# Hyena mixer between a fused backbone's FFN halves: tables loaded in another place, first transposes between the last input blocks, evictions ahead of a weight split, first and last pointwise pass in halves

**Profiler page.** How to read it: one execution, slowest core, us unless ns; L and a number is a source line. 1 busy time by engine, 2 the same in 40 slices (tenths; PEclk the granted TensorE clock), 3 DMA queues, 4 the chain that set the end, 5 groups by cost and what they waited for, 6 DMA issues and landing times.

```text
span 1987.2 us, 25026 instructions
## 1 busy us (share of the span) xinstructions
PE 1944.0 (98%) x9586; PEld 1580.2 (80%) x9586; DVE 1214.4 (61%) x1608; ACT 658.4 (33%) x676; POOL 85.6 (4%) x169
## 2 busy tenths in 40 slices
PE   8999999999999999999999999999999999899998
PEld 3688888877876778888888788888877768599998
DVE  6876766568658848676754877323264337765445
ACT  5632222233231133212222421222243347444343
POOL 0001010000000000100100000000000000000000
PEclk9899999999999999999999999999999999999999
DMA  9356555332230014555544255222312223044553
GB/s 350 127 179 207 178 203 180 137 106 85 84 121 1 34 59 166 198 186 194 198 141 148 101 195 193 103 105 93 132 64 81 78 85 117 33 147 172 190 176 121
DMA packets 48321, 271.64 MB, mean 137 GB/s; under 512 B 5380, under 2 KB 6148, under 8 KB 24840
## 3 DMA queue, kind: packets, MB, share of 16 engines
q1 hardware_dynamic: 28536, 194.30, 27.6%
q0 software_dynamic: 19728, 76.55, 11.4%
HBM read 269.79 MB, written 1.05 MB: 136 GB/s over the span
## 4 chain that ended last, share of the span: by engine, by line
PE 92%; DVE 5%; ACT 2%; issue 1%; DMA 0%; DVEq 0%; ACTq 0%; SPq 0%
PE ps L1435 25%; PE ps L1436 25%; PE ps L1437 25%; PE ps L1762 2%; PE ps L1843 1%; PE ps L1752 1%; PE ps L1464 1%; PE ps L1465 1%; PE ps L1470 1%; PE ps L1467 1%; PE ps L1934 1%; PE ps L1805 1%; PE ps L1428 1%; PE ps L1478 1%; PE ps L1474 1%; PE ps L1682 1%
## 5 line engine op out<-in xcount | busy, mean ns | idle before, releaser
L1435 PE MATMUL ps<-act_hi,w_hi 128*128 128x512 f32 (+1 forms) x2560 | 919.9, 359 | 7.5 <-DVE w_lo L807 4.7
L1436 PE MATMUL ps<-act_lo,w_hi 128*128 128x512 f32 (+1 forms) x2560 | 916.8, 358 | 0.0
L1437 PE MATMUL ps<-act_hi,w_lo 128*128 128x512 f32 (+1 forms) x2560 | 916.7, 358 | 0.0
L807 DVE TENSOR_TENSOR w_lo<-w_raw,w_hi 128x2048 fp32r<-128x2048 f32 x167 | 382.5, 2290 | 472.4 <-ACT w_hi L414 472.4
L1435 PEld LDWEIGHTS ps<-act_hi,w_hi 128*128 128x128 f32 x2560 | 483.9, 189 | 83.6 <-issue 5.6
L1436 PEld LDWEIGHTS ps<-act_lo,w_hi 128*128 128x128 f32 x2560 | 484.1, 189 | 70.5 <-issue 0.5
L1437 PEld LDWEIGHTS ps<-act_hi,w_lo 128*128 128x128 f32 x2560 | 484.1, 189 | 70.6
L414 ACT ACTIVATE w_hi<-w_raw 128x2048 fp32r<-128x2048 f32 x172 | 329.2, 1914 | 621.2 <-PE ps L1437 597.0
L834 DVE SCALAR_TENSOR_TENSOR ada_w<-ada_w,cond_bc 128x1024 f32<-128x1024 f32 x128 | 156.0, 1218 | 0.0
L834 DVE SCALAR_TENSOR_TENSOR ada_prod<-ada_w,cond_bc 128x1024 f32<-128x1024 f32 x128 | 155.9, 1218 | 0.0
L463 ACT ACTIVATE silu_g<-ps 128x1024 f32<-128x1024 f32 (+1 forms) x44 | 40.4, 919 | 294.7 <-PE ps L1437 294.7
(11 more groups left out here) (229 smaller groups left out, 1337.5 us busy)
## 6 DMA issues: line engine op xcount, KB each, us to landing
w_raw<-w_stream_dram SPq DMA_DIRECT2D x172, 1024.0 KB, 4.7
ada_w<-ada_rows_dram POOLq DMA_DIRECT2D x128, 512.0 KB, 3.7
ada_raw<-ada_stream_dram POOLq DMA_DIRECT2D x4, 1024.0 KB, 12.2
ada_in<-ada_stream_dram POOLq DMA_DIRECT2D x4, 1024.0 KB, 15.7
bd<-bd_dram SPq DMA_DIRECT2D x4, 768.0 KB, 6.5
edecay<-log_decay_dram SPq DMA_DIRECT2D x4, 512.0 KB, 9.9
h<-tokens_dram SPq DMA_DIRECT2D x1, 2048.0 KB, 12.3
wg<-wg_dram SPq DMA_DIRECT2D x3, 512.0 KB, 4.4
```

Source lines behind the costliest of these rows:

```text
L807: dve.tensor_tensor(w_lo[:, g % 2, :], w_raw[:, g % 2, :], w_hi[:, g % 2, :].bitcast(F32), ALU.subtract).then_inc(w_lo_done, 1)
L1435: pe.matmul(out, wh, xh, start=start, stop=False)
L1436: pe.matmul(out, wh, xl, start=False, stop=False)
L1437: return pe.matmul(out, wl, xh, start=False, stop=stop)
```

**Old kernel.**

- median of 3 runs (lowest to highest): 1992.23 us (1989.78 to 1994.12)
- profiled execution: own time, span: 1989.16 us, 1987.2 us
- mean granted TensorE clock: 0.988
- PE busy: 1944.0 us (98%)
- DVE busy: 1214.4 us (61%)
- ACT busy: 658.4 us (33%)
- chain that ended last, by engine: PE 92%, DVE 5%, ACT 2%, issue 1%
- inverse transforms (L1762 PE): x256, 61.4 us busy, 7.6 us idle before

**Computes.**

```python
def long_conv(z, k_freq, skip):
    n = z.shape[1]
    zf = jnp.fft.rfft(z, n=2 * n, axis=1)
    y = jnp.fft.irfft(zf * k_freq[None], n=2 * n, axis=1)[:, :n]
    return y + z * skip.astype(jnp.float32)

def hyena_mixer(u, w_in, b_in, conv_w, conv_b, ..., skip, w_out, b_out):
    n = u.shape[1]
    proj = conv_centred(u @ w_in + b_in, conv_w, conv_b).astype(jnp.float32)
    x1, x2, v = jnp.split(proj, 3, axis=-1)
    k = hyena_filters(...)
    k_freq = jnp.fft.rfft(k, axis=1)
    z = x1 * long_conv(v, k_freq[0], skip[0])
    z = x2 * long_conv(z, k_freq[1], skip[1])
    return z.astype(u.dtype) @ w_out + b_out
```

**Change tried.** The tables of the transform (`dft_h`, `dft_i`) move from the place of `act_lo` to that of `ada_w`, the buffers of the modulation rows, and are loaded once the 52 rows of the first FFN are used; the queue of the other rows waits for the last inverse. The transposes of stages 0 and 1 go between input blocks 10 and 11, into two pairs of PSUM banks. ScalarE evicts the transposes of stage 0 ahead of block 11's outputs and those of stage 1 right after them, and splits weight block 46 in stage 2 instead of ahead of both; VectorE makes the low part of it behind the first two input splits of the output product. forward(0) takes its even half first. The pointwise passes of stages 0 and 7 go in two halves, each of which releases half of the inverse. A few small matmuls (`keep_warm`) are put in.

```diff
--- before.py
+++ after.py
@@ -49,6 +49,7 @@
 ADA_PAIRS = 4
 ADA_FIRST = 16
 ADA_TILES = 144 - ADA_FIRST
+ADA_FFN = 52
 ALLC, CTXC, LATC = slice(0, TOK), slice(0, CTX), slice(CTX, TOK)
 SEQS = ((slice(0, CTX), 0), (slice(CTX, TOK), 1))
 
@@ -156,8 +157,8 @@
         kst = over("kst", [P, 2, 4, D], kst_at)
         hyp = scratch
         pad = over("pad", [P, 2, 2, 258], tmp_at)
-        dft_h = over("dft_h", [P, 2, 2, P], act_at + 24576)
-        dft_i = over("dft_i", [P, 2, 2, 256], act_at + 28672)
+        dft_h = over("dft_h", [P, 2, 2, P], ada_at + 8192)
+        dft_i = over("dft_i", [P, 2, 2, 256], ada_at + 10240)
         zt = over("zt", [P, 2, 2, 512], act_at)
         zf = over("zf", [P, 2, 4, 512], act_at + 8192)
         pwa = over("pwa", [P, 2, 512], tmp_at)
@@ -218,6 +219,7 @@
         f_pe, f_act, f_dve = sem("filter_pe"), sem("filter_act"), sem("filter_dve")
         pad_zero, pad_ready, conv_step = sem("pad_zero"), sem("pad_ready"), sem("conv_step")
         t_done, t_evac, fwd_done, fwd_evac = sem("t_done"), sem("t_evac"), sem("fwd_done"), sem("fwd_evac")
+        pw_half = sem("pw_half")
         pw_done, inv_done, z_done, hy_step = sem("pw_done"), sem("inv_done"), sem("z_done"), sem("hy_step")
         comb_step = sem("comb_step")
         k_skip, k_folded, odd_ready = sem("k_skip"), sem("k_folded"), sem("odd_ready")
@@ -254,6 +256,10 @@
         def rb_bank(n):
 
             return 6 if n else 4
+
+        def turn_bank(st):
+
+            return 4 if st == 1 else 6
 
         def inv_bank(st):
 
@@ -326,13 +332,11 @@
             filter_unit(3)
             load_w(0)
             load_w(1)
-            load_pairs(2, 22)
-            load_w(46)
-
-            sp.wait_ge(w_used, G_HYOUT)
+            load_pairs(2, 18)
+            sp.wait_ge(adaw_used, 2 * ADA_FFN)
             sp.dma_start(dft_h[:], dram["dft_f"]).then_inc(s_dft, 16)
             sp.dma_start(dft_i[:], dram["dft_i"]).then_inc(s_dft, 16)
-            load_w(47)
+            load_pairs(38, 5)
             load_w(48)
 
             sp.wait_ge(pw_done, 8)
@@ -377,12 +381,17 @@
                            dram["cond_rows"].to_broadcast([P, 2 * D])).then_inc(cond_loaded, 16)
             for s in range(2):
                 pool.dma_start(ada_w[:, s], dram["ada_rows"][s]).then_inc(adaw_loaded[s], 16)
-            with pool.Fori(1, ADA_TILES // 2) as q:
-                for s in range(2):
-                    pool.wait_ge(adaw_used, 4 * q - 2 + 2 * s)
-                    pool.dma_start(ada_w[:, s],
-                                   dram["ada_rows"][bass.ds(2 * q + s, 1)].rearrange("a p k -> (a p) k")
-                                   ).then_inc(adaw_loaded[s], 16)
+            def ada_rows(first, end):
+                with pool.Fori(first, end) as q:
+                    for s in range(2):
+                        pool.wait_ge(adaw_used, 4 * q - 2 + 2 * s)
+                        pool.dma_start(ada_w[:, s],
+                                       dram["ada_rows"][bass.ds(2 * q + s, 1)].rearrange("a p k -> (a p) k")
+                                       ).then_inc(adaw_loaded[s], 16)
+
+            ada_rows(1, ADA_FFN // 2)
+            pool.wait_ge(inv_done, 8)
+            ada_rows(ADA_FFN // 2, ADA_TILES // 2)
 
 
             pool.wait_ge(s_mask, 16)
@@ -625,23 +634,36 @@
                     act.activation(pad[:, t, :, 1:257],
                                    ps[:, 2 * (j % 2) + t, :].rearrange("p (s n) -> p s n", s=2), ACT.Identity,
                                    bias=vec[:, bass.ds(at["hy_b_in"] + tile + 4 * i, 1)]).then_inc(pad_ready, 1)
-                split_w(G_HYIN + j + 2, i)
-
-            hy_in(0)
-            hy_in(1)
-            with act.Fori(0, 5) as i:
-                hy_in(2, i)
-                hy_in(3, i)
-            for st in range(8):
+                if j < 11:
+                    split_w(G_HYIN + j + 2, i)
+
+            def turned_in(st):
+
                 act.wait_ge(t_done, st + 1)
                 if st >= 2:
                     act.wait_ge(fwd_done, 2 * st - 2)
-                act.activation(zt[:, st % 2], ps[:, 6:8, :], ACT.Copy).then_inc(t_evac, 1)
-                act.wait_ge(fwd_done, 2 * st + 1)
+                act.activation(zt[:, st % 2], ps[:, turn_bank(st):turn_bank(st) + 2, :], ACT.Copy).then_inc(t_evac, 1)
+
+            hy_in(0)
+            hy_in(1)
+            with act.Fori(0, 4) as i:
+                hy_in(2, i)
+                hy_in(3, i)
+            hy_in(10)
+            act.wait_ge(w_used, G_HYIN + 12)
+            turned_in(0)
+            hy_in(11)
+            turned_in(1)
+            for st in range(8):
+                if st >= 2:
+                    turned_in(st)
+                act.wait_ge(fwd_done, 2 * st + (1 if st else 2))
                 if st >= 2:
                     act.wait_ge(inv_done, st - 1)
                 act.activation(zf[:, (st + 1) % 2].rearrange("p (a t) n -> p a t n", t=2)[:, :, 1], ps[:, 2:4, :],
                                ACT.Copy).then_inc(odd_ready, 1)
+                if st == 2:
+                    split_w(G_HYOUT + 1)
             first, rest = out_proj(1, ALLC, lambda b, i: hyp[:, 2 * b:2 * b + 2, :],
                                    lambda e, b: e.wait_ge(z_done, 7))
             first()
@@ -1160,7 +1182,7 @@
                     conv(dst, t, at["hy_conv_w"], 24, at["hy_conv_b"], tile, i, 4, conv_step)
                     if tile == 0:
                         split_w(G_HYIN + 2)
-                if j > 0:
+                if 0 < j < 11:
                     split_w(G_HYIN + j + 2, i)
 
             steps = [0]
@@ -1187,9 +1209,11 @@
                     ins = dve.tensor_scalar(h[:, m, c], h[:, m, c], gb[:, m, cd:cd + 1], None, ALU.add)
             own(ins)
             hy_in(1)
-            with dve.Fori(0, 5) as i:
+            with dve.Fori(0, 4) as i:
                 hy_in(2, i)
                 hy_in(3, i)
+            hy_in(10)
+            hy_in(11)
             dve.wait_ge(conv_step, 72)
             dve.wait_ge(k_folded, 4)
 
@@ -1205,21 +1229,24 @@
 
                 o, c = st // 4, st % 2
                 z, k = zf[:, (st + 1) % 2], kst[:, o, :, c * 512:c * 512 + 512]
-                zr, zi, kr, ki = z[:, 0:2], z[:, 2:4], k[:, 0:2], k[:, 2:4]
                 if st > 0:
                     dve.wait_ge(pw_done, st)
                 if st > 1:
                     dve.wait_ge(z_done, st - 1)
                 dve.wait_ge(fwd_evac, st + 1)
-                dve.tensor_tensor(pwa[:], zi, ki, ALU.mult)
-                own(dve.tensor_tensor(pwb[:], zr, ki, ALU.mult))
-                dve.wait_ge(hy_step, steps[0])
-                own(dve.tensor_tensor(zr, zr, kr, ALU.mult))
-                own(dve.tensor_tensor(zi, zi, kr, ALU.mult))
-                dve.wait_ge(hy_step, steps[0] - 1)
-                dve.tensor_tensor(zr, zr, pwa[:], ALU.subtract)
-                dve.wait_ge(hy_step, steps[0])
-                dve.tensor_tensor(zi, zi, pwb[:], ALU.add).then_inc(pw_done, 1)
+                parts = (slice(0, 256), slice(256, 512)) if st in (0, 7) else (slice(0, 512),)
+                for part in parts:
+                    zr, zi, kr, ki = z[:, 0:2, part], z[:, 2:4, part], k[:, 0:2, part], k[:, 2:4, part]
+                    a, b = pwa[:, :, part], pwb[:, :, part]
+                    dve.tensor_tensor(a, zi, ki, ALU.mult)
+                    own(dve.tensor_tensor(b, zr, ki, ALU.mult))
+                    dve.wait_ge(hy_step, steps[0])
+                    own(dve.tensor_tensor(zr, zr, kr, ALU.mult))
+                    own(dve.tensor_tensor(zi, zi, kr, ALU.mult))
+                    dve.wait_ge(hy_step, steps[0] - 1)
+                    dve.tensor_tensor(zr, zr, a, ALU.subtract)
+                    dve.wait_ge(hy_step, steps[0])
+                    dve.tensor_tensor(zi, zi, b, ALU.add).then_inc(pw_done if part.stop == 512 else pw_half, 1)
 
             def gate(st):
 
@@ -1720,7 +1748,7 @@
 
             in_pair(G_HYIN, ALLC, 1)
             skip_rows(3)
-            with pe.Fori(0, 5) as i:
+            with pe.Fori(0, 4) as i:
                 hy_in(2, i)
                 hy_in(3, i)
 
@@ -1731,22 +1759,29 @@
                     pe.wait_ge(conv_step, 24)
                 else:
                     pe.wait_ge(z_done, st - 3)
-                if st > 0:
+                if st > 1:
                     pe.wait_ge(t_evac, st)
-                else:
+                elif st == 0:
                     pe.wait_ge(k_folded, 4)
                 for t in range(2):
                     for ct in range(4):
                         n = slice(s * 256 + t, s * 256 + 256, 2)
-                        mm = pe.transpose(ps[:, 6 + t, ct * P:ct * P + P], hyp[:, 4 * c + ct, n], ident[:])
+                        mm = pe.transpose(ps[:, turn_bank(st) + t, ct * P:ct * P + P], hyp[:, 4 * c + ct, n], ident[:])
                 mm.then_inc(t_done, 1)
 
             def forward(st):
                 pe.wait_ge(t_evac, st + 1)
```

(28 more changed lines are left out.)

**Effect.** Change in run time: -0.43%.

| | before | after |
|---|---|---|
| median (lowest to highest) | 1990.46 us (1988.23 to 1994.12), 5 runs | 1981.83 us (1979.89 to 1983.58), 5 runs |
| span of the profiled execution | 1987.2 us | 1979.3 us |
| ratio after / before | | 0.9957, 95% interval 0.9946 to 0.9967 |
| from the eviction after the last input block to the output block | 109.78 us | 98.71 us |
| PE idle in that stretch | 11.09 us | 3.55 us |

The time before was taken again beside the changed kernel; with the new runs its median is 1990.46 us. The change is 8.6 us faster by the medians and 7.9 us by the spans.

What follows compares the result with a forecast made beforehand. TensorE was taken to set the time almost everywhere but idle at the mixer's two ends; 6.5 us front plus 4.3 back made 10.8, less unrolled code 10.3, giving 1982.0 us, range 1978.0 to 1987.0.

Steps and rivals of the forecast that it cites:

- ScalarE's queue as the front end's path: Front end: transposes evicted ahead of the last block's outputs and weight split let VectorE's first sum start 3.5 us earlier.
- The second inverse is released by VectorE: Front end: VectorE's pass, next sum, pass and first gate release the second inverse near 611.5 instead of 618.03: 6.5 us.
- The gain is kept: Behind the second inverse: TensorE's 11.3 us stage is again longer than VectorE's, so the 6.5 us stay won.
- the late term: Back end: the last inverse, in halves, ends at 688.0 instead of 692.3: 4.3 us.
- unrolled code: Whole kernel: a deduction for unrolled code, taking the summed gain from 10.8 to 10.3 us.
- The back end: Last inverse: in halves it starts when the one before ends (681.2) and ends at 688.0 instead of 692.3: 4.3 us.
- The late weight split and gate: Back end: the split (2.3 us) ahead of the last gate ends it near 691.2; TensorE wants it at 692.1: free.
- off the path: The tables' earlier load and the later modulation rows were claimed not to lie on the path; no size given.
- The strongest case against the gain: Both ends into first output blocks: idle time moves, clock stays low, late split and gate stall: 1997 us; slower 0.02.

**Why the prediction came out right, and which of its steps did not hold.**

The main cause: at the two ends of the Hyena stages TensorE waits less, and its matmuls behind the waits run at the lower clock for less time. From the eviction after the last input block to the first output block there were 109.78 us and are now 98.71. Waiting (idle time and dummy matmuls) is 4.06 us less of it, 7.03 instead of 11.09. The first forward transform takes 3.71 us instead of 5.42 (mean granted clock 1.00 instead of 0.65), the first inverse 7.46 instead of 10.07 (1.00 instead of 0.71), the last no more than 7.03 (half of the joined 14.05) instead of 8.86; only the second takes more, 8.83 instead of 6.91. The mean granted clock there rose from 0.92 to 0.98. About 2.8 us more left the stretch because the transposes of the first two stages lie ahead of it now (the transposes in it took 9.45 us and take 6.66). They are paid for there: from the eviction two blocks earlier, which came at 560.72 us before and at 560.65 after, the last block's end is 21.77 us away before and 23.55 after, 1.78 us more. So the kernel was 9.36 us ahead at the first output block (692.27 to 682.91 us) in the profiled executions; the time fell from 1990.46 to 1981.83 us, ratio 0.9957 (0.9946 to 0.9967).

The forecast was 1982.0 us, reached from a time before of 1992.23 us and a gain of 10.3. Measured beside each other, the gain is 8.6 us. That the forecast lies within 0.2 us of 1981.83 is luck: the time before came out 1.8 us lower when it was taken again, and the gain 1.7 us smaller.

**ScalarE's queue as the front end's path: right.** It was forecast that the transposes, evicted ahead of the last block's outputs and ahead of the weight split, let VectorE's first sum start 3.5 us earlier, and that VectorE's convolutions would allow no more. It started 3.87 us earlier (594.11 to 590.24), and only 0.25 us behind the last convolution. With ScalarE's old order put back alone, while the transposes stayed between the input blocks, the first sum came 4.5 us later against the end of the last input block, 1.5 of them by the forward transform at a lower clock, and the kernel took 1985.43 us, 3.6 us more than the changed one (4.5 more than in the second set of runs of the changed kernel, 1980.89 us). The order of the evictions is thus the largest part of the front end. For this first sum, moving the transposes wins nothing alone: in that kernel it was 1.1 us nearer to the block's end than before (10.52 to 11.62 us), and the block ends 1.8 us later.

**The second inverse is released by VectorE: right.** The sum gave it a start 6.5 us earlier, for VectorE's chain of pass, sum, pass and gate, and it was 7.16 us. What the old second inverse waited for was the first one, which took 10.07 us at a mean granted clock of 0.71. Of the 7.16 us, 3.87 come with the first sum; the other 3.29 lie between it and the second inverse, 23.92 us before and 20.63 after. Two kernels tell what they are. With the first pass in one piece and a first inverse of 7.17 us at full clock, the chain has 21.02 us there; with both passes in one piece and a first inverse of 10.17 us, at a clock of 0.70, 24.03. So some 3.0 of the 3.29 us are the clock of the first inverse, and 0.4 are the halves. At full clock the early start of the first inverse is thus worth almost nothing: with the first pass in one piece the kernel took 1978.97 us, no more than the changed one with its 1981.83. The halves of the first pass cost VectorE 7.48 us (592.63 to 600.11) for what takes about 7.0 in one piece, and move TensorE's wait: 3.26 us ahead of the first inverse become 2.5 us ahead of the second. In all six traces that have the halves TensorE idled at most 1.9 us ahead of the first inverse, and it took 7.46 us; in the two without them it idled 3.26 us, and the clock fell once. That the halves guard against this fall fits these eight traces, but eight are too few to show it.

**"The gain is kept" behind the second inverse: missed by 1.9 us.** This is the step that failed: the forecast had TensorE go on from the second inverse with all that its earlier start had won. All matmuls of the new order were reckoned at full clock, and the new idle time of 2.5 us was created ahead of the second inverse without a price. In both profiles of the changed kernel that inverse took 8.83 us instead of 6.91, in a stretch with a mean granted clock of 0.81, that is, partly at 1.2 instead of 2.4 GHz. A kernel whose code is the same up to there had 7.14 us behind the same 2.52 us of idle time. Of the five traces with this wait, those of the kernels with another order or without dummies at the front end included, three had 8.8 us and two 7.14, so the loss is a chance and not a certainty. In the changed kernel 5.24 of the 7.16 us were left; 0.23 of the 1.92 us that are missing come with any wait ahead of an inverse (7.14 us behind one at full clock), 1.7 with the clock. With the late term the sum is 6.5 - 1.9 + 4.3 = 8.9 us, or 8.4 with the 0.5 us that the forecast took off for unrolled code, which no run here shows; 8.6 were measured. At the output block the profiled executions were 9.36 us apart, and 1.4 of that went in later stages that the change doesn't touch.

**The back end: right by the trace, not settled by the times.** The forecast was 4.3 us, with the last inverse in halves joined to the one before. From the start of the last inverse but one to the output block there are 14.05 us instead of 18.18: 4.1 us. With the last pass in one piece alone it was 18.19 us again. In the medians the part is less clear: 0.9 us between the kernels with and without it (1982.72 and 1981.83), and 3.0 us where the first pass was whole too (1981.97 and 1978.97), each less than the spread of the runs behind it. Since 1.7 of the 4.1 us are the lower clock behind 2.2 us of idle time (8.86 against 7.14 us), executions that keep the clock there would gain about 2.4 us; all three profiles with the last pass whole had the low one, so this is argued and not shown.

**The late weight split and gate: right, free.** They ended at 686.6 us, and TensorE was busy for all of 10.50 us from 682.5 on. The later modulation rows moved nothing on the chain. The earlier load of the tables cost nothing either, but "off the path" is true of the old order alone. Before, the second table was asked for only after the last input block:

```profile
582.70 0.43 SPq L334 DMA_DIRECT2D dft_i<-dft_i_dram  x1
dft_i<-dft_i_dram SPq DMA_DIRECT2D x1, 512.0 KB, 3.6
```

With 3.6 us to its landing it was there at about 586.3, 3.8 us behind the block's end (582.49). The first forward transform, which waits for both tables, came at 588.57 before, but in the changed kernel it starts 1.08 us behind the block's end. An estimate from these rows is that tables loaded in the old place would have held it by 2.7 us. VectorE's part of the weight split is of the same kind: before, it took 2.28 us at 587.97, and behind the last convolution of the new order, which ends at 589.99, it would have held the first sum (590.24) until about 592.3. No run put either of the two back.

**The strongest case against the gain** was that idle time moves and the clock stays low into the output blocks, for 1997 us. Half of it came, in small: the idle time of the first inverse did move to the second, and cost 1.9 us there. But the clock was back at the end of that inverse, and full in the output block.

What stays open is whether dummy matmuls ahead of the second inverse would win the 1.9 us for certain. With five of them the inverse took 7.14 us and the kernel 1980.19 us. But with none there, two other kernels whose code ahead of that inverse differs from the changed one's not at all or only by missing dummies had 7.14 us as well.

**What to carry to other kernels.**

At the seam between two stages, write down each engine's queue across the seam and move what the next engine waits for ahead of what only a later one needs: evicting the transposes ahead of the last outputs and of a weight split, and not behind them, was worth 3.6 us of the time here. Ask too what the earlier start now needs earlier, such as a table that used to land in time. Before an operation is cut into halves for an early start, ask which engine releases the step after next; where it is not the one that starts early, the wait only moves, and with it the place where TensorE's clock can fall. Price each idle gap of TensorE twice, as it stands and with the next group of matmuls at the lower clock, and take the difference as spread rather than as gain.

**What the runs showed of the hardware.**

Behind an idle gap of 2.5 or 3.3 us, TensorE's clock fell or did not, with the same instructions ahead of it: behind 2.52 us of idle time the second inverse took 8.83 us twice (mean granted clock 0.81) and 7.14 us once (1.00), and behind 3.26 us the first inverse took 10.17 us once (0.70) and 7.17 us once (1.00). Behind 2.2 us the last inverse took 8.86 us in all three traces that have the gap. The Trainium skill, "TensorE: Matmul & The Clock Gate", section "What's actually happening", says that the point at which the clock changes is not tied to the kernel and differs between runs of one kernel; these traces agree in that executions with the same code up to the gap differ by 1.7 and 3.0 us; the two traces of the changed kernel itself don't differ there. Seven dummy calls at the front end did not decide it: without them the second inverse took 7.14 us, and the kernel 1980.06 us. The same spread lies in parts that no kernel here changed: from 60 to 75 us of the span the mean granted clock was 0.66 before, 0.70 in the changed kernel, and 0.50 with the last pass whole, whose last input block ended 2.95 us later than in the changed kernel. It is one reason why differences of 1 to 2 us between the medians of five or six runs were not resolved here.
